# A transformer layer with routed experts: the next job's rows turned behind weight piece 9, and the projection's epilogue taken from PSUM

### Which function is being tuned?

```python
u = _rmsnorm(h, g_attn[l])
proj = u @ w_in[l]                                  # 1040 x 1024 @ 1024 x 2304
qa = _rope(_rmsnorm(qa.reshape(B, L, SWA_HQ, SWA_DH), g_q_swa[l]), pos)     # ka, qd, kd alike
...
v = _rmsnorm(h, g_ffn[l]).reshape(B * L, D_MODEL)
y = _moe(v, w_router[l], b_router[l], w_mlp1[l], b_mlp1[l], w_mlp2[l], b_mlp2[l])

def _rope(x, pos):
    ...
    x1, x2 = xf[..., : d // 2], xf[..., d // 2:]
    out = jnp.concatenate([x1 * cos - x2 * sin, x2 * cos + x1 * sin], axis=-1)

def expert_block(args):                             # inside _moe: 32 experts, 4 of them per token
    xb, e = args
    a = xb @ w_mlp1[e] + b_mlp1[e]                  # 1024 -> 2048
    return _clamped_swiglu(a) @ w_mlp2[e] + b_mlp2[e]   # 1024 -> 1024
```

### Which lines change?

Two changes in one. In the expert stage, for jobs of kind "one", the next job's rows are turned behind weight piece 9 and not behind piece 7, and their high and low parts are taken before the splits of k = 10; other kinds stay as they were. In the projection the copy of a result from PSUM to `pr` is gone: ScalarE squares out of PSUM, VectorE normalises out of PSUM, the head gains are multiplied into a table of cosines and sines beforehand, the rotation takes one multiplication on VectorE and one on GpSimd, rotation and transposition come one pipeline step earlier, and the ring of weight pieces has 13 places instead of 14.

```diff
-        RAW, RING, GW = 4, 14, 512
+        RAW, RING, GW = 4, 13, 512
         LATE = 2 * KC - RING
...
-                    act.copy(pr[0:r, h % 2, 0:w], pp[0:r, i % 4, 0:w]).then_inc(proj_out, 1)
+                    h, w = i - FH, heads(i)[1]
+                    if h >= 1:
+                        act.wait_ge(hs_done, h)
+                    act.activation(sq[0:r, 0:w], pp[0:r, i % 4, 0:w], ACT.Square).then_inc(sq_done, 1)
+                    if g == NG - 1:
+                        act.copy(v_all[0:r, t, 0:128], pp[0:r, i % 4, 128:256]).then_inc(proj_out, 1)
...
-                dve.tensor_tensor(split_heads(qn[0:r, h % 2, 0:w], d), split_heads(pr[0:r, h % 2, 0:w], d),
+                dve.tensor_tensor(split_heads(qn[0:r, h % 2, 0:w], d), split_heads(pp[0:r, i % 4, 0:w], d),
...
-                for s in range(2):
-                    ins = dve.tensor_tensor(x[:, :, s, :], q[:, :, s, :], cos, ALU.mult)
+                dve.tensor_tensor(split_heads(t1[0:r, 0:w], d), split_heads(qn[0:r, h % 2, 0:w], d), rope_gain(i, 0), ALU.mult
+                                  ).then_inc(t1_done, 1)
...
+            def make_table(g):
+                d, gain = groups[g][3:5]
+                c, n = (0 if d == DH else 2 * 32), d // 2
+                gains_of = (gains if d == DH else gaind)[:, gain, :]
+                for part in range(2):
+                    out = table[:, g % 2, part, 0:T * d].rearrange("p (t s n) -> p t s n", t=T, s=2)
+                    for s in range(2):
+                        half = gains_of[:, s * n:(s + 1) * n].unsqueeze(1).broadcast_to((P, T, n))
+                        pool.tensor_tensor(out[:, :, s, :], rope[:, :, c + part * n:c + (part + 1) * n], half, ALU.mult
+                                           ).then_inc(table_done, 1)
...
-                pool.tensor_tensor(v, v, table[0:r, gain, :].unsqueeze(1).broadcast_to((r, nh, d)), ALU.mult).then_inc(gain_done, 1)
...
-                for s in range(2):
-                    pool.tensor_tensor(y[:, :, s, :], q[:, :, 1 - s, :], sin, ALU.mult).then_inc(t2_done, 1)
+                pool.tensor_tensor(split_heads(t2[0:r, 0:w], d), split_heads(qn[0:r, h % 2, 0:w], d), rope_gain(i, 1), ALU.mult
+                                   ).then_inc(t2_done, 1)
...
-                if FH <= m - 3 < NI:
-                    transpose_qk(m - 3)
+                if FH <= m - 2 < NI:
+                    transpose_qk(m - 2)
...
                 for k in range(NP):
+                    if k == 10 and kind == "one":
+                        keep_x0(j + 1)
                     split(j, k + AHEAD)
...
                     if k == 8:
-                        keep_x0(j + 1)
+                        if kind != "one":
+                            keep_x0(j + 1)
                         for half in halves:
                             keep_h(j, 1, half, kind)
...
                     if k == 8:
                         dve.sem_inc(b1_used, 1)
+                    if k == (10 if kind == "one" else 8):
                         keep_x0(j + 1)
                     split(j, k + AHEAD)
...
                     if k in (5, 8):
                         for half in halves:
-                            if k == 8:
+                            if k == 8 and kind == "one":
+                                pe.wait_ge(t_lo[0], j * 2 + 1)
+                            elif k == 8:
                                 pe.wait_ge(x0_lo, j + 2)
                             transpose_h(j, k // 8, half, kind)
-                    if k == 7:
+                    if k == 9 and kind == "one":
+                        pe.wait_ge(t_lo[0], j * 2 + 2)
+                        transpose_x0(j + 1)
+                    if k == 7 and kind != "one":
                         for half in halves:
                             pe.wait_ge(t_lo[half], j * 2 + (half + 1))
                         transpose_x0(j + 1)
```

More of the change, by code:

```diff
@@ L113, in project @@
         ident = sb("ident1", [P, P])
-        pr = sb("pr", [P, 2, GW])
+        table = sb("rope_gain", [P, 2, 2, T * DH])
         sq = sb("sq", [P, GW])
@@ L138, in project @@
         sq_done, hs_done, hstd_done = sem("head_squares"), sem("head_sums"), sem("head_std")
-        qn_done, gain_done, t1_done, t2_done, ro_done = (sem("qn_done"), sem("gain_done"), sem("t1_done"),
-                                                        sem("t2_done"), sem("rotated"))
+        qn_done, table_done, t1_done, t2_done, ro_done = (sem("qn_done"), sem("table_done"), sem("t1_done"),
+                                                         sem("t2_done"), sem("rotated"))
         qk_ps, hi_done, lo_done = sem("qk_transposed"), sem("hi_done"), sem("lo_done")
+        rope_set = sem("rope_set")
         qk_stored = [sem(f"qk_stored{i}") for i in range(2)]
@@ L150, in heads, with rope_gain @@
             return rows[t], w, d, gain, (0 if d == DH else 2 * 32)
+        def rope_gain(i, part):
+            r, w, d = heads(i)[0:3]
+            g, t = items[i]
+            return table[0:r, g % 2, part, t * d:(t + 1) * d].unsqueeze(1).broadcast_to((r, w // d, d))
         def split_heads(ap, d):
@@ L206, in _ @@
                          ).then_inc(const_landed, 16)
+            sp.wait_ge(rope_set, 1)
             sp.dma_start(rope[0:N_META, NT, :], a["rope"][SEQ:KEYS, :]).then_inc(const_landed, 16)
@@ L216, in _ @@
                 load_w(p)
-            for m in range(NI + 5):
+            for m in range(NI + 4):
                 if m + 3 < T:
@@ L222, in _ @@
                         load_w(p + RAW)
-                if FH <= m - 4 < NI:
-                    store(m - 4)
+                if FH <= m - 3 < NI:
+                    store(m - 3)
             for i in range(2):
@@ L291, in _ @@
             norm(1)
-            for m in range(NI + 5):
+            for m in range(NI + 4):
                 if 1 <= m <= NI:
                     evict(m - 1)
-                if FH <= m - 4 < NI:
-                    high_qk(m - 4)
+                if FH <= m - 3 < NI:
+                    high_qk(m - 3)
                 if m < NI:
@@ L311, in _ @@
             step = chained(dve, dve_chain)
+            dve.memset(rope[:, NT, :], 0.0).then_inc(rope_set, 1)
             dve.memset(eps[:, :], EPS).then_inc(consts_set, 1)
@@ L350, in normalise @@
                 if h >= 2:
-                    dve.wait_ge(t2_done, 2 * (h - 1))
-                dve.tensor_tensor(split_heads(qn[0:r, h % 2, 0:w], d), split_heads(pr[0:r, h % 2, 0:w], d),
+                    dve.wait_ge(t2_done, h - 1)
+                    dve.wait_ge(t1_done, h - 1)
+                dve.tensor_tensor(split_heads(qn[0:r, h % 2, 0:w], d), split_heads(pp[0:r, i % 4, 0:w], d),
                                   hr[0:r, 0:nh].unsqueeze(2).broadcast_to((r, nh, d)), ALU.mult).then_inc(qn_done, 1)
             def rotate(i):
-                r, w, d, _, c = heads(i)
-                h, nh, t = i - FH, w // d, items[i][1]
-                dve.wait_ge(gain_done, h + 1)
+                r, w, d = heads(i)[0:3]
+                h = i - FH
+                dve.wait_ge(qn_done, h + 1)
+                dve.wait_ge(table_done, 4 * items[i][0])
                 if h >= 1:
                     dve.wait_ge(ro_done, 2 * h)
-                q, x, y, o = (split_halves(b, d) for b in (qn[0:r, h % 2, 0:w], t1[0:r, 0:w], t2[0:r, 0:w], ro[0:r, h % 2, 0:w]))
-                cos = rope[0:r, t, c:c + d // 2].unsqueeze(1).broadcast_to((r, nh, d // 2))
-                for s in range(2):
-                    ins = dve.tensor_tensor(x[:, :, s, :], q[:, :, s, :], cos, ALU.mult)
-                ins.then_inc(t1_done, 1)
+                dve.tensor_tensor(split_heads(t1[0:r, 0:w], d), split_heads(qn[0:r, h % 2, 0:w], d), rope_gain(i, 0), ALU.mult
+                                  ).then_inc(t1_done, 1)
+                x, y, o = (split_halves(b, d) for b in (t1[0:r, 0:w], t2[0:r, 0:w], ro[0:r, h % 2, 0:w]))
                 dve.wait_ge(t1_done, h + 1)
-                dve.wait_ge(t2_done, 2 * (h + 1))
+                dve.wait_ge(t2_done, h + 1)
                 if h >= 2:
                     dve.wait_ge(qk_ps, h - 1)
-                dve.tensor_tensor(o[:, :, 0, :], x[:, :, 0, :], y[:, :, 0, :], ALU.subtract).then_inc(ro_done, 1)
-                dve.tensor_tensor(o[:, :, 1, :], x[:, :, 1, :], y[:, :, 1, :], ALU.add).then_inc(ro_done, 1)
+                dve.tensor_tensor(o[:, :, 0, :], x[:, :, 0, :], y[:, :, 1, :], ALU.subtract).then_inc(ro_done, 1)
+                dve.tensor_tensor(o[:, :, 1, :], x[:, :, 1, :], y[:, :, 0, :], ALU.add).then_inc(ro_done, 1)
             def low_qk(i):
@@ L390, in _ @@
             dve.tensor_scalar(gaind[:, 0, :], gaind[:, 0, :], DQ ** -0.5, None, ALU.mult).then_inc(consts_set, 1)
-            for m in range(NI + 5):
-                if FH <= m - 4 < NI:
-                    low_qk(m - 4)
+            for m in range(NI + 4):
+                if FH <= m - 2 < NI:
+                    rotate(m - 2)
+                if FH <= m - 3 < NI:
```

(39 more changed lines are left out.)

### Where does the old version spend its time?

The page is one execution under the profiler, slowest core; times in us unless marked ns, Lnnn a source line. Parts: engine busy times, 40 slices in busy tenths (PEclk is TensorE's granted clock), DMA queues, the critical chain, the costliest instruction groups (busy, mean ns, idle before and its releaser), DMA issues. The chain is left out here.

```text
span 2576.3 us, 35239 instructions
## 1 busy us (share of the span) xinstructions
PE 2331.1 (90%) x10673; PEld 1742.2 (68%) x10674; DVE 1893.4 (73%) x2430; ACT 1474.7 (57%) x1721; POOL 533.4 (21%) x612
## 2 busy tenths in 40 slices
PE   6999699999979659989899989999999998988995
PEld 5777565555548547777778767777777777777772
DVE  4698456989956457787876768777877778787873
ACT  4222354878844247676764566666666667577661
POOL 0466100111102322121211112121211212122210
PEclk9999798999989779999999989999999999999995
DMA  4233712322115289798987789887988779899985
GB/s 157 58 111 96 163 40 81 67 55 45 34 59 102 58 318 363 271 379 265 364 318 224 251 270 341 307 284 248 332 293 292 257 246 367 298 324 385 343 293 183
DMA packets 257892, 575.90 MB, mean 224 GB/s; under 512 B 24976, under 2 KB 57104, under 8 KB 253568
## 3 DMA queue, kind: packets, MB, share of 16 engines
q1 hardware_dynamic: 235232, 518.14, 58.1%
q0 software_dynamic: 21088, 52.30, 9.2%
q10 hardware_dynamic: 1488, 4.39, 0.4%
HBM read 532.44 MB, written 61.19 MB: 230 GB/s over the span
## 5 line engine op out<-in xcount | busy, mean ns | idle before, releaser
L1739 DVE TENSOR_TENSOR wlo<-raw,whi 128x2048 fp32r<-128x2048 f32 x387 | 881.3, 2289 | 281.1 <-ACT whi L1634 279.7
L1634 ACT CAST whi<-raw 128x2048 fp32r<-128x2048 f32 x387 | 731.0, 1910 | 231.3 <-PE gl_ps L1909 140.3
L1911 PE MATMUL gl_ps<-whi,xt_hi 128*128 128x512 f32 x1056 | 420.0, 398 | 38.1 <-DVE wlo L1739 26.4
L1913 PE MATMUL gl_ps<-whi,xt_lo 128*128 128x512 f32 x1056 | 413.8, 392 | 0.0
L1912 PE MATMUL gl_ps<-wlo,xt_hi 128*128 128x512 f32 x1056 | 413.7, 392 | 0.0
L1911 PEld LDWEIGHTS gl_ps<-whi,xt_hi 128*128 128x128 f32 x1056 | 199.5, 189 | 89.8 <-issue 25.0
L1913 PEld LDWEIGHTS gl_ps<-whi,xt_lo 128*128 128x128 f32 x1056 | 199.5, 189 | 42.8
L1912 PEld LDWEIGHTS gl_ps<-wlo,xt_hi 128*128 128x128 f32 x1056 | 199.8, 189 | 39.7
L1911 PE MATMUL y_ps<-whi,ht_hi 128*128 128x512 f32 x512 | 214.9, 420 | 0.0
L1912 PE MATMUL y_ps<-wlo,ht_hi 128*128 128x512 f32 x512 | 208.4, 407 | 0.0
L1913 PE MATMUL y_ps<-whi,ht_lo 128*128 128x512 f32 x512 | 207.8, 406 | 0.0
(11 more groups left out here) (268 smaller groups left out, 3965.7 us busy)
## 6 DMA issues: line engine op xcount, KB each, us to landing
raw<-in_w_mlp SPq DMA_DIRECT2D x390, 1024.0 KB, 6.4
b<-in_b_mlp SPq DMA_DIRECT2D x33, 1024.0 KB, 8.0
k_st<-qk_dram SPq DMA_DIRECT2D x32, 260.0 KB, 7.4
xs<-in_x SPq DMA_DIRECT2D x16, 512.0 KB, 4.9
w_in_raw<-in_w_in SPq DMA_DIRECT2D x32, 256.0 KB, 3.0
q_st<-qk_dram SPq DMA_DIRECT2D x32, 256.0 KB, 6.6
qk_dram<-qk_hi SPq DMA_DIRECT2D x24, 256.0 KB, 2.5
qk_dram<-qk_lo SPq DMA_DIRECT2D x24, 256.0 KB, 3.1
```

The lines of the kernel that those rows point to most:

```text
L1634: act.copy(whi[:, k % SPL, :], raw[:, k % RAW, :]).then_inc(hi_done, 1)
L1739: dve.tensor_tensor(wlo[:, k % SPL, :], raw[:, k % RAW, :], whi[:, k % SPL, :].bitcast(F32), ALU.subtract).then_inc(lo_done, 1)
L1911: pe.matmul(bank, xh[:, half, kc, :], hi, start=start, stop=False, skip_group_check=True)
L1913: return pe.matmul(bank, xl[:, half, kc, :], hi, start=False, stop=stop, skip_group_check=True)
```

### How fast was the old version?

| quantity | value |
|---|---|
| median of 3 runs | 2577.84 us (2577.45 to 2580.57) |
| the profiled execution, its own time | 2577.95 us |
| its span | 2576.3 us |
| TensorE (PE) busy | 2331.1 us (90%) |
| VectorE (DVE) busy | 1893.4 us (73%) |
| ScalarE (ACT) busy | 1474.7 us (57%) |
| GpSimd (POOL) busy | 533.4 us (21%) |
| bytes moved by DMA | 575.90 MB, mean 224 GB/s |

### Faster or slower?

New time over old: 0.9901, so faster.

The changed kernel took 2554.11 us (median; 2548.69 to 2557.70) against 2579.2 us before, measured beside it: a ratio of 0.9901, with a 95% interval of 0.9881 to 0.9922. That is 25 us, or 1.0%, faster. The profiled execution took 2551.15 us with a span of 2549.5 us.

What follows compares the result with a forecast made beforehand. In the experts TensorE waits on hidden rows and next rows' low part behind VectorE, not the weight stream; in the projection TensorE is nearly always busy. 2577.8 - 7 - 4 gave about 2566 us; predicted 2565 us, range 2540 to 2580 us.

Steps and rivals of the forecast that it cites:

- 7 us from the experts: Expert stage: moving the turning two pieces later nets 0.4 us a job, about 7 us over 18 jobs.
- 4 us from the projection: Projection: 3 to 6 us from a shorter drain and smoother last group, less 1 or 2 us; called 4 us.
- the drain at the end and the narrow last group: Projection: one epilogue stage less, no PSUM copy and one GpSimd multiplication instead of three should gain 3 to 6 us.
- the smaller ring of weight pieces: Projection: holds one weight piece more back at each change of group, which can return 1 or 2 us.
- the 5.6 us for which TensorE waited for weight splits: Projection: read from the profile before, beside 5.4 us for rotated rows; TensorE was otherwise nearly always busy.
- fewer operations on GpSimd: Projection: one multiplication instead of three on GpSimd, counted within the 3 to 6 us from drain and last group.
- the 3.25 us wait for the low part of the next job's rows: Expert stage: seems to go, but TensorE would still wait for hidden rows, gaining some 1.2 us; 58 us if wholly gone.
- the turning of the next job's rows, now on the path: Expert stage: eight turning matmuls, about 0.8 us, formerly within waiting time, lie behind piece 9 on the job's path.
- The way to the slower side: Expert stage: late splits hold TensorE up 0.7 us a job, kernel about 2586 us; chance 0.13 of slower by over 0.2%.

### Why was the prediction right in kind and short in size?

The change made the kernel 25 us faster. The forecast was 2565 us, 13 us below before, with a range of 2540 to 2580 us; its sum had 7 us from the experts and 4 us from the projection. The measured 2554.11 us lies inside the range, but the gain is twice the forecast. Each part, put in alone, brought 13 us.

**The main cause in the projection** is that GpSimd does less beside VectorE. With only GpSimd's work of before cut short, and order, copies and ring left alone, the last turned (transposed) rows of the projection came at 264.0 us, as with the whole change (263.9 us), and not at 276.2 us. With the whole change and more work put on GpSimd they came at 322.6 us. VectorE's multiplications with both inputs in SBUF stood still until a GpSimd operation already under way had ended: the one with the cosine took 1080 ns on average before, each slow one ending 0.28 or 0.29 us behind a GpSimd operation, and 426 ns with GpSimd's work cut short.

**The term that was mis-sized is the projection's.** The forecast looked for 3 to 6 us in the drain at the end and the narrow last group, took 1 or 2 us off for the smaller ring of weight pieces, and credited nothing to the wide items (one row tile of 512 columns each) in the middle, although it had named the 5.6 us for which TensorE waited for weight splits. The runs showed 12 to 13 us. The end did bring 3.3 us: from the last wide rows to the last rows of all it took 35.1 us before and 31.8 us now. But it took 31.8 us too with GpSimd's work alone cut short, so the shorter epilogue isn't needed for that. Most of the gain, 10.5 us, lies in the wide items, which took 6.51 us each on average and take 6.01 us now. (The two make 13.8 us; some 1.5 us are lost ahead of the wide items, and why stays open.) Of the 10.5 us, TensorE stood idle for 5.8 us (136.8 us with 131.0 us busy; now it has no gap). About 3.4 us more, an estimate from the granted clock of 0.89 over 16.0 us and 0.90 over 16.9 us, are matmuls at half clock (1.2 in place of 2.4 GHz) behind the two longest waits: behind the 1.78 us wait at 134.9 us matmuls took 0.63 us in place of 0.40 us. The last 1.3 us stay open. The forecast did count fewer operations on GpSimd as a gain, but didn't look for their effect on VectorE, though the same multiplication of 256 columns took 0.42 us in some places and 1.26 to 1.52 us in others. Nor is there a sign that the smaller ring cost anything: with 13 places TensorE has no wait for weight splits.

**The mechanism in the experts was right.** It was forecast that most of the 3.25 us wait for the low part of the next job's rows would not go, since the hidden rows, which TensorE needs as well, come only 1.1 us earlier, and that the turning of the next job's rows, now on the path, takes back most of that: 0.4 us for each of the 18 jobs with one half. Measured at full clock it is 38.98 - 38.66 = 0.32 us a job, and TensorE still waits 2.96 us, for the hidden rows. The waits lay side by side: with the hidden rows computed earlier in the kernel before, the time was 2575.58 us against 2579.07 us (a ratio of 0.9991, 0.9981 to 1.0); with them computed earlier in the changed kernel it fell to 2531.65 us, where the wait for them is 0.74 us and a new one of 1.65 us, for their low part, has come.

**What the forecast left out in the experts is the clock.** The expert stage became 11.5 us shorter. Of these, about 18 x 0.32 = 5.8 us are the shorter job. Behind the wait some jobs ran at half clock, which made them about 1.6 us longer: 13 before and 10 after, which makes 4.8 us. That the waits cause them is shown: with waits of 0.74 and 1.65 us in place of the 2.96 us there were none. That 2.96 us cause fewer than 3.25 us rests on 13, 12 and 13 in three traces with the old turning against 10, 10 and 10 in three with the new one, and isn't shown beyond that. So the forecast of 13 us came near half of the result with a projection term that was too small and without the clock; that the range held it is owed to its width.

**The way to the slower side** was that splits of the next job would come late and hold TensorE up by 0.7 us a job. It didn't happen: in the job looked at, the low part of the next job's rows is finished at 2309.2 us, and TensorE never stops for it; for the splits of the first layer's weights it waits 13.7 us in 8 waits, none longer than 1.7 us, and before the change it waited 26.4 us in 9, with one of 12.8 us.

### What carries over to other kernels?

Before taking a list of waits as the most that can be won, compare the durations of equal operations: where an operation takes 0.4 us in one place and 1.1 us in another, look at what the engine beside it was doing. Taking work off GpSimd can gain more in VectorE's time than in GpSimd's own. Where two waits end about a microsecond apart, the removal of the later one is worth at most the distance to the other. To the length of a wait of TensorE belong the matmuls that run at half clock behind it.

### What was not expected of the hardware?

Two multiplications of 128 x 640 per item on GpSimd, with no semaphore that VectorE waits for, made the projection 58.7 us longer: each addition of 256 columns on VectorE went from 0.47 us to about 1.74 us, and these additions lie on the chain of the item. The operation of VectorE that reads PSUM kept its 0.68 us. What the same work on GpSimd would cost beside other operations of VectorE was not measured.
